# Routing of a mixture of experts: 18 unread TensorE products ahead of the index product, the table of experts behind the indices, first rows split ahead of the weights

**Profiler page.** How to read it: one execution, slowest core, us unless ns; L and a number is a source line. 1 busy time by engine, 2 the same in 40 slices (tenths; PEclk the granted TensorE clock), 3 DMA queues, 4 the chain that set the end, 5 groups by cost and what they waited for, 6 DMA issues and landing times. The chain is left out here.

```text
span 1474.3 us, 22400 instructions
## 1 busy us (share of the span) xinstructions
PE 1345.9 (91%) x8237; PEld 1207.5 (82%) x8237; DVE 932.6 (63%) x1319; ACT 639.0 (43%) x960; POOL 302.1 (20%) x320
## 2 busy tenths in 40 slices
PE   7999999999999978999998869999938999999990
PEld 5999999999999978989997648888736888887870
DVE  4579766611245355776776566446178999898973
ACT  6331211122220033444543254233126888888864
POOL 0011111100000004646461001000003333333320
PEclk9999999999999988999998759999958999999995
DMA  5011112222211145362532665342155889899938
GB/s 216 29 43 33 52 59 96 94 100 90 74 58 58 47 121 146 72 126 60 118 65 93 244 187 172 101 129 86 45 189 169 268 268 267 264 269 273 280 56 288
DMA packets 118685, 199.22 MB, mean 135 GB/s; under 512 B 64412, under 2 KB 89244, under 8 KB 113732
## 3 DMA queue, kind: packets, MB, share of 16 engines
q1 hardware_dynamic: 103028, 140.70, 30.7%
q0 software_dynamic: 15568, 57.37, 14.0%
HBM read 202.12 MB, written 49.41 MB: 171 GB/s over the span
## 5 line engine op out<-in xcount | busy, mean ns | idle before, releaser
L98 PE MATMUL c_ps<-hn_lo,c_whi 128*128 128x368 f32 x936 | 177.5, 332 | 0.0
L98 PE MATMUL c_ps<-hn_hi,c_wlo 128*128 128x368 f32 x936 | 176.7, 331 | 0.0
L98 PE MATMUL c_ps<-hn_hi,c_whi 128*128 128x368 f32 x936 | 176.7, 331 | 0.0
L2329 DVE TENSOR_TENSOR e_winlo<-e_win,e_winhi 128x2048 fp32r<-128x2048 f32 x66 | 151.2, 2292 | 21.0 <-ACT e_winhi L2257 18.6
L98 PEld LDWEIGHTS c_ps<-hn_lo,c_whi 128*128 128x128 f32 x936 | 159.4, 188 | 4.8 <-issue 4.8
L98 PEld LDWEIGHTS c_ps<-hn_hi,c_whi 128*128 128x128 f32 x936 | 159.9, 188 | 0.0
L98 PEld LDWEIGHTS c_ps<-hn_hi,c_wlo 128*128 128x128 f32 x936 | 159.9, 188 | 0.0
L82 ACT CAST c_whi<-near 128x1024 fp32r<-128x1024 f32 x40 | 41.9, 1048 | 216.6 <-PE c_ps L98 216.6
L2257 ACT CAST e_winhi<-e_win 128x2048 fp32r (+1 forms) x66 | 122.8, 1915 | 4.1 <-DMA e_win<-in_w_gate_up 3.0
L2170 POOL DMA_INDIRECT x_rows<-e_ys,idx_out x33 | 82.2, 2492 | 147.1 <-ACT e_ys L2282 147.1
L603 DVE SCALAR_TENSOR_TENSOR c_y<-c_raw,c_taps,c_y 128x1128 f32<-128x1128 f32 x60 | 83.6, 1394 | 7.0 <-DVE c_y L599 2.1
(11 more groups left out here) (507 smaller groups left out, 2695.3 us busy)
## 6 DMA issues: line engine op xcount, KB each, us to landing
e_win<-in_w_gate_up SPq DMA_DIRECT2D x33, 2048.0 KB
e_wdn<-in_w_down SPq DMA_DIRECT2D x33, 1024.0 KB
near<-in_w_in SPq DMA_DIRECT2D x40, 512.0 KB, 3.5
rc_eb<-g_rows SPq DMA_DIRECT2D x10, 1040.0 KB, 5.8
o_land<-in_w_out SPq DMA_DIRECT2D x8, 768.0 KB, 6.7
x_rows<-o_land POOLq DMA_DIRECT2D x12, 512.0 KB, 4.7
near<-g_rows SPq DMA_DIRECT2D x10, 507.0 KB
kv<-in_xT SPq DMA_DIRECT2D x4, 1104.0 KB, 9.4
```

Of the source, the lines that this page charges most:

```text
L98: mm = pe.matmul(dst, left(x, k), right(z, k), start=(n == 0 and k == 0), stop=(n == 2 and k == ks - 1))
L2329: dve.tensor_tensor(win_r[1][:, r % 2, ks, :], landed(win, here)[:, ks, :], win_r[0][:, r % 2, ks, :].bitcast(F32), ALU.subtract).then_inc ...
```

**Old kernel.**

- time, median of 3 runs: 1477.06 us (1474.86 to 1481.85)
- profiled execution: time: 1476.02 us
- profiled execution: span: 1474.3 us
- TensorE (PE) busy: 1345.9 us, 91%
- VectorE (DVE) busy: 932.6 us, 63%
- ScalarE (ACT) busy: 639.0 us, 43%
- mean granted TensorE clock: 0.948 of full

**Task.**

```python
def hier_moe(h, w_router_g, w_router_e, w_gate, w_up, w_down):
    p_grp = jax.nn.softmax(jnp.einsum('bld,dg->blg', h, w_router_g), axis=-1)
    g_idx = jnp.argmax(p_grp, axis=-1)
    ...
    top_v, top_i = lax.top_k(jax.nn.softmax(le_sel, axis=-1), TOP_K)
    top_v = top_v / jnp.sum(top_v, axis=-1, keepdims=True)
    e_idx = g_idx[..., None] * EXP_PER_GROUP + top_i
    comb = ...                       # weight of every (token, expert)
    hg = jnp.einsum('bld,edf->blef', h, w_gate)
    hu = jnp.einsum('bld,edf->blef', h, w_up)
    act = jax.nn.silu(hg) * hu * comb[..., None]
    return jnp.einsum('blef,efd->bld', act, w_down)
```

**Patch.** After the counts TensorE gets 18 fp32 products of a matrix of ones with 512 columns of ones, whose result nobody reads; the index product stands behind them in its queue. Four of VectorE's operations on the table move from ahead of the index product's result to behind the indices, and their two buffers move out of the memory into which the rows are gathered. At block 0 VectorE splits the rows (`take_x`) ahead of the weights (`split_win`).

```diff
+def keep_busy(pe, bank, ones, n):
+    for _ in range(n):
+        pe.matmul(bank, ones[:], ones[:].unsqueeze(1).to_broadcast([P, 4, P]), start=True, stop=True)
...
-        early_3 = early_2[:, 3 * NK * NBLK:]
-        owned, weighed = (early_3[:, i * NBLK * (NE - 1):(i + 1) * NBLK * (NE - 1)].rearrange("p (r e) -> p r e", r=NBLK)
-                          for i in range(2))
+        owned, weighed = (part[:, 0:NBLK * (NE - 1)].rearrange("p (r e) -> p r e", r=NBLK)
+                          for part in (early[:, NK * P:], ps_g[:, 1]))
...
             pe.matmul(ps_cnt[:, 0:NT9 * NE], ones[:], sel[:].rearrange("p t e -> p (t e)"), start=True, stop=True
                       ).then_inc(pe_s, 1)
+            keep_busy(pe, ps_g[:, 0], ones, 18)
             for k in range(TOPK):
                 pe.wait_ge(ready, 2 * k + 5)
...
             link(dve.tensor_tensor(weighed[first], owned[first], over_experts(alt), ALU.mult))
-            link(dve.tensor_reduce(tf[first, 1].unsqueeze(2), weighed[first], AX.X, ALU.add))
-            link(dve.tensor_tensor(weighed[first], owned[first], over_experts(coef), ALU.mult))
-            link(dve.tensor_reduce(tf[first, 2].unsqueeze(2), weighed[first], AX.X, ALU.add))
-            link(dve.tensor_scalar(tf[first, 2], tf[first, 2], 1.0, 16.0, ALU.add, ALU.mult))
             link(dve.tensor_copy(spares[:], spares_i[:]))
             dve.wait_ge(pe_s, 2)
             link(dve.tensor_scalar(who[:], ps_idx[:, 0:NBLK], -1.0, 0.0, ALU.add, ALU.max))
...
             dve.tensor_copy(idx_out[:], unused[:]).then_inc(ready, 1)
 
+            link(dve.tensor_reduce(tf[first, 1].unsqueeze(2), weighed[first], AX.X, ALU.add))
+            link(dve.tensor_tensor(weighed[first], owned[first], over_experts(coef), ALU.mult))
+            link(dve.tensor_reduce(tf[first, 2].unsqueeze(2), weighed[first], AX.X, ALU.add))
+            link(dve.tensor_scalar(tf[first, 2], tf[first, 2], 1.0, 16.0, ALU.add, ALU.mult))
...
             dve.memset(eps[:], EPS)
+            take_x(0)
             split_win(0, 0)
             split_win(0, 1)
-            take_x(0)
```

**After the run.** New time over old: 1.003, so close to no change.

| | before | after |
|---|---|---|
| time, median | 1476.64 us (6 runs, 1474.86 to 1481.85) | 1481.35 us (6 runs, 1479.79 to 1483.23) |
| profiled execution: span | 1474.3 us | 1480.0 us |
| mean granted TensorE clock | 0.948 | 0.956 |

The ratio is 1.003, with a 95% interval from 1.0018 to 1.0041: 4.7 us slower, a small difference but clear of the noise. TensorE got more clock and the kernel took longer.

The account below looks back on a forecast made before the run. The prediction took TensorE's wait for VectorE's serial slot chain, then the index product, to hold up everything later. Fill 3.1 us plus order on VectorE 1.4 us gave +4.5 us: 1481.5 us, range 1474.5 to 1489.

Parts of the forecast that it names:

- The term of the fill: Between counts and index product on TensorE: the 18 products outlast the wait, so the index product ends 3.1 us late.
- the order on VectorE: At block 0, VectorE waits for the first converted rows where it could split weights; 1.4 of 2.1 us counted as lost.
- The length of the fill: In the 10.4 us wait after the counts: 18 products, two or three at half clock, take about 17.4 us, ending near 1106.7.
- What the clock gives back: Index product behind the fill: at full clock some 4.0 us instead of 7.95, ending near 1110.7.
- The table is not on the path: Table operations behind the indices: no cost, because block 0 waits longer for the gathered rows.
- The shift reaches the end whole: From about 1160 us on TensorE is almost never idle, so a shift there should reach the end whole.
- The way to the other side: Fill fits or is mostly hidden, index product ends at 1103.7, block 0 at full clock: about 1472 us; chance of faster 0.05.

**Why the prediction was right.**

The main cause of the measured 4.7 us (1476.64 to 1481.35 us) is that the 18 unread products are longer than the wait that they fill. TensorE could have begun the index product 11.73 us behind the first count product; behind the fill it began at 18.83. It then ran at full clock, in 4.13 us instead of 7.95, which gave back 3.8 of the 7.1 us lost: the indices came 3.27 us late. Beside 1476.67 us for the kernel before, the changed kernel with the fill taken out took 1477.44 us; the kernel before with the fill alone put in, 1479.54; the changed kernel with 36 products 1497.23; and with 10 products, which just fit, 1475.24, which is less than before. The new order on VectorE adds about 1 us.

That 1481.5 us was forecast and 1481.35 measured is closer than the terms deserve. The term of the fill was 0.2 us too small, that of the order on VectorE about 0.4 too large, and the forecast started from 1477.06 us where the six runs have a median of 1476.64. Together that puts it some 0.6 us too high, and a cost that no term held (the last stretch, below) or the scatter of the runs made up for it: that much is luck. The mechanism, a fill that takes more than the clock gives back, was right.

Point by point:

- *The length of the fill.* The prediction took 0.85 us for a product at full clock from another fp32 product of 512 columns, twice that at half, let two or three pass before the clock rose, and had the fill end at 1106.7 us. It ended at 1106.6: the starts lie 0.43 us apart at full clock and 0.85 at half, two instructions to a product, and the clock rose between 1093 and 1095 us, after two to three products.
- *What the clock gives back.* Forecast were 4.0 us for the index product at full clock, its end near 1110.7 and a delay of 3.1 us. Measured were 4.13 us, and 3.27 us of delay. The granted clock was 0.50 (1.2 GHz) through the index product of before and 1.00 (2.4 GHz) through the one behind the fill. The Trainium skill (TensorE: Matmul & The Clock Gate, Part 1) says that the array is at half clock by default, that sustained work releases it and an idle stretch brings the gate back. The kernel after agrees, with 0.50 at the start of the fill, 1.00 in the index product, and 0.50 again from 1115 us on, when TensorE had waited for the gathered rows since 1111.2. The kernel before does not fit so simply: its index product kept TensorE busy for 7.95 us in the trace, and the clock stayed at 0.50 to its end. Why the fill raised the clock and that product did not, no run here shows.
- *The order on VectorE.* The prediction counted 1.4 us as lost because VectorE waits for the first converted rows where it could split weights. With the rows split ahead of the weights in the kernel before, and nothing else changed, the SiLU of block 1 moved from 21.10 to 22.11 us behind the indices, 1.0 us, and at block 32 the loss was 0.7. The mechanism was right, the term too large.
- *The table is not on the path.* The prediction took the four moved operations on the table to cost nothing, since block 0 waits longer for the gathered rows. This holds in the changed kernel only because of the swap. With the table behind the indices, the weights still first and no fill, the SiLU of block 0 came 17.91 us behind the indices instead of 14.01: the table then holds the split of the weights, and the rows queue behind that. With the swap VectorE splits the rows first, and these come about 7 us behind the index product anyway: in the changed kernel VectorE was done with the table and still waited 0.78 us for them, and only some 1.0 us remains. The prediction's reason left out that the weights' split waits for the table too. The swap pays for the table's move; it is a cost only against the old order.
- *The shift reaches the end whole.* From block 1 to block 32 it stayed between 4.4 and 4.6 us, 0.30 of them from ahead of the counts. TensorE had little idle time there that could absorb it: from 1160 to 1430 us it was busy for 265.6 of 270 us.
- *The way to the other side.* The prediction put a fill that fits, with block 0 at full clock too, at about 1472 us. With 10 products the indices came 3.69 us early, close to the 3.9 of that sum, yet the time was 1475.24: the clock fell back before block 0 all the same (0.50 from 1107 to 1113 us), and the order on VectorE took 0.9 us of the lead by block 1 and 0.7 by block 32.

One cost stood in no term. From the last SiLU to the end of the span the profiled execution of the changed kernel took 45.2 us, the one before 44.1, and TensorE's clock accounts for the difference. It fell inside the last down product (0.51 from 1442 to 1444 us), whose last pair of instructions came 9.96 us behind the last SiLU instead of 8.79. First the kernel before, then the kernel after:

```profile
1437.48 0.74 PE L2221 MATMUL e_psd<-e_wdnlo,e_athi 128*128 128x512 f32 x2 [0.59 <-DVE e_wdnlo L2504]
...
1438.98 0.62 PE L2221 MATMUL e_psd<-e_wdnlo,e_athi 128*128 128x512 f32 x2
```

```profile
1442.01 1.22 PE L2225 MATMUL e_psd<-e_wdnlo,e_athi 128*128 128x512 f32 x2 [0.59 <-DVE e_wdnlo L2509]
...
1444.73 0.95 PE L2225 MATMUL e_psd<-e_wdnlo,e_athi 128*128 128x512 f32 x2
```

What stays open: the clock fell there in four of the eight profiles (the changed kernel with 18, 10 and 36 products, and the kernel before with the rows split first), though TensorE's waits ahead of it were alike in all (about 1.4 and 0.6 us). What decides it is not shown, nor how often it fell in executions that were not profiled. With 36 products the stretch was only 43.7 us in spite of it; the part behind TensorE's last product was 1.6 us shorter there, and the cause of that is open too.

**What to carry to other kernels.**

Work put into a wait only to raise the clock has to end when the wait ends: price it at the half-clock rate until the clock rises and at the full rate behind that (here 10 products, the first two or so at half clock, took 10.64 us in a wait of 10.4 us, and 18 more on top of 18 delayed the indices by 15.27 us, 0.85 each). What it can win is bounded by the half-speed work right behind it, here 3.8 us of a product of 7.95. The clock was lost again at the next wait, more than 5 us for the gathered rows, and the changed kernel with 10 products was only 1.4 us faster than the kernel before. Whether fewer than 10 would do was not tried. When work is moved behind a result, look at everything that the moved work gates: a table that is ready late can be harmless with one order of its readers and cost 3.9 us with another.

**What the runs showed of the hardware.**

The index product kept TensorE busy for 7.95 us without a gap in the trace of the kernel before, and the granted clock was 0.50 to its end; it did not rise in the kernels without the fill, with the swap alone or with the table alone either, where the product again took 7.95 us. The fill began at the same clock at 1089.35 us, and there it rose between 1093 and 1095 us. In the kernel with the table alone the clock had come back to 1.00 by 1117 us; a wait of only 2.35 us, from 1117.0 to 1119.36 us, was followed by half clock: the windows show 1.00 during the wait and 0.58, then 0.50, behind it:

```profile
1117.00:1119.30 2.30, 0.01 (x1) 0.00 (x0) 2.30 (x3) 2.30 (x2) 0.31 (x1) 1.00 0.43 162
1119.30:1121.00 1.70, 1.64 (x4) 1.33 (x5) 1.70 (x3) 1.41 (x2) 0.00 (x0) 0.58 0.22 89
1121.00:1123.00 2.00, 2.00 (x6) 1.57 (x5) 1.10 (x1) 0.00 (x0) 0.00 (x0) 0.50 0.00 0
```

A wait of about that length did not always end so. At block 1 TensorE waited 2.01 us in the kernel before (to 1131.40 us), and the clock stayed at 1.00; with 36 fill products it waited 1.95 us at the same place (to 1152.26 us), and the clock was 0.66 from 1152 to 1154 us and 0.50 from 1154 to 1156. Which of the two comes of a short wait could not be read from its length here.
